# Experts' outputs summed into the residual in DRAM by GpSimd's accumulating scatters, and the residual's SBUF place lent to weight loads

## The chip, the cores and the metric

One core of a Trainium2 chip runs the whole kernel. The metric is device time in microseconds (us) of one launch, the median of the runs; lower is better. The engines are TensorE (PE, with its weight loads PEld), VectorE (DVE), ScalarE (ACT), GpSimd (POOL) and SyncE (SP). SP, ACT and POOL issue DMAs; the DMA engines, sixteen for this core, move the bytes for all three.

## The reference

Two transformer blocks on 512 tokens of width 1024. The first ends in a mixture of 32 experts, two per token, then an RMS norm; the second begins with a layer norm and two mixer and feed-forward layers.

```python
def first_block(x, ...):                       # x: 512 tokens x 1024
    x = x + mixer_layer(rmsnorm(x, norm_mix), ...)
    h = rmsnorm(x, norm_ffn)
    x = x + hier_moe(h, ...)                   # 2 of 32 experts per token
    return rmsnorm(x, norm_final)

# hier_moe, per assignment (token, expert e, weight w): 512 * 2 = 1024 of them
gate, up = split(tok @ w_gate_up[e], 2)        # 1024 x 512
y[token] += w * ((silu(gate) * up) @ w_down[e])  # 256 x 1024

def second_block(x, ...):
    h = layer_norm(x, ln_in_g, ln_in_b)
    for l in range(2): ...                     # mixer, then SwiGLU of width 2816
```

The change is in how `x + hier_moe(h)` is summed, and in the memory that holds `x` meanwhile.

## The kernel before, in words

Five programs, one per engine, are written out by hand and meet through semaphores; nothing reorders them. The residual of the first block, `X1` (four tiles of 128 tokens by 1024, 16 KB per partition), is finished by `merged` (L1649) at the end of the first block's mixer, semaphore `mg_x1` counting half tiles. The route stage then makes the normed tokens `XN2`, and `store_normed` (L1724) writes its four tiles to the DRAM tensor `H2`, all four from ACT's queue (`scalar_route`). POOL gathers each expert's token rows from `H2` once all four have landed.

**Weights.** Each expert takes three 1 MB loads ("pairs" of 512 KB chunks): two of `w_gate_up`, one of `w_down`; 96 loads in all. `load_chunks` (L449) issues them from SP in the order of use, into 16 places of 8 KB per partition listed in `PAIRS` (L140). The first 16 loads wait only for the place's earlier tenant: `w_used` of the last product of the mixer for the places 16 to 29 (`RING`), and so on. From the 17th on, a load waits until PE has used the load that held its place 16 loads ago.

**Experts.** PE runs for each expert the transposes of its up to 64 tokens (L2041), gate and up (L2054), the transpose of the activated rows (L2066) and down (L2079). ACT copies the result from PSUM to one of two buffers `YS` (L2130; `mo_y`), once the scatter that read that buffer two experts ago has landed (`ys0`, `ys1`). POOL then scatters the rows to the DRAM tensor `Y2` (L2174), which has one place for each of the 1024 assignments. POOL's order is: gather of expert c+3, scatter of expert c-1, next c. Gathers and scatters skip the slots that hold no token.

**Final.** When all scatters have landed and ACT has passed the (here unused) branch for crowded experts (semaphore `over`), ACT loads the first half of `Y2` and SP the second, 512 KB per tile into `YA`. DVE adds the two halves (L2342), adds the sum to `X1` (L2344), multiplies by the gain (L2355) and takes the layer norm's statistics. Between the experts' weights and this, SP issues the three broadcast gains (`sync_gains`) and the first four chunks of the second block's weights (`mix0`).

The crowded-expert branch (`over`, more than 64 tokens for one expert) is compiled but runs no round with these inputs. The functions that the diff touches:

Of the kernel before, what the change touches and what calls it, by code (L numbers as in the profile page):

```python
# [135 lines left out]


SINGLES = [(0,), (1,), (2,), (3,)]
TAIL, GATED, RING, MERGED, GAINS = 4, 10, 16, 22, 30
PAIRS = [(4, 5), (6, 7), (8, 9), (30, 31), (10, 11), (12, 13), (14, 15), (0, 1), (2, 3), (16, 17), (18, 19), (20, 21), (22, 23), (24, 25), (26, 27), (28, 29)]  # L140

# [33 lines left out]
def build_program(nc, io):  # L175
    with ExitStack() as ctx:
# [1 line left out]


        goes_on = {  # L180
# [5 lines left out]
            "m_s": ("at_s", 96), "m_m": ("at_m", 96), "m_x": ("at_x", 96), "m_r": ("at_r", 48), "m_t": ("at_t", 96), "m_h": ("at_h", 48),  # L186
            "m_l": ("at_l", 48), "m_pv": ("at_pv", 48), "tr_v": ("at_p", 96), "tr_h1": ("aq_dup", 5), "jb_mm": ("aq_tr", 13),
            "jb_hi": ("aq_hi", 0), "jb_lo": ("aq_lo", 13), "m_o": ("at_oh", 8), "qk0_h": ("at_ol", 8), "qk0_l": ("cq_tr", 4),
# [24 lines left out]
        def at(name, n=0):  # L213

            return sem(name), goes_on.get(name, (name, 0))[1] + n
# [6 lines left out]
        Y2 = nc.dram_tensor("s_y2", [2 * S, D], F32).ap()  # L222
# [5 lines left out]
        for cell, a, m in ((20, "at_s", "m_s"), (22, "at_m", "m_m"), (24, "at_x", "m_x"), (26, "at_r", "m_r"), (18, "at_t", "m_t"), (16, "at_h", "m_h"), (28, "at_l", "m_l"), (30, "at_p", "tr_v")):  # L228
            goes_on[f"w_raw{cell}"] = (a, ATT[a])
            goes_on[m] = (a, ATT[a] + 16 * landed[cell])  # L230

        def halved_by(i):

# [137 lines left out]
        M.pos = ring0  # L371
        raw2 += [M.f(2, 1024) for _ in range(3)] + late2[3:7] + [gains]
        assert M.pos <= FX
        raw += [x[:, i, :] for x in raw2[2:] for i in range(2)]
        M.pos = M.size - 3072
        gF, gL, bL = M.f(1024), M.f(1024), M.f(1024)
# [72 lines left out]
        def load_chunks(e, first, end):  # L449
            for i, cells, before in LOADS:  # L450
                if not first <= i < end:
                    continue
                if before in WHOLE:
                    e.wait_ge(*at("w_used", before + 1))
                elif before is not None:
                    e.wait_ge(*at("w_lo", halved_by(before)))
                elif RING <= cells[0] < GAINS:
                    e.wait_ge(*at("w_used", CH["up0"]))
                elif GATED <= cells[0] < RING:
                    e.wait_ge(*at("mg_v", 40))  # L460
                elif cells[0] >= TAIL:
                    e.wait_ge(*at("w_used", CH["wout"]))
                if len(cells) == 1:
                    e.dma_start(view(raw[cells[0]], i), chunks[i][0]).then_inc(sem(f"w_raw{cells[0]}"), 16)
                else:
                    _, a, b = chunks[i]
                    d = raw2[cells[0] // 2].rearrange("p a b -> p (a b)").rearrange("p (a b) -> p a b", a=2 * a)
                    e.dma_start(d, twins[i]).then_inc(sem(f"w_raw{cells[0]}"), 16)
# [1255 lines left out]
        def store_normed(e, t):  # L1724

            e.wait_ge(*(at("n2_xn", t + 1) if t < 3 else at("n2_x3", 1)))
            e.dma_start(H2[t * P:t * P + P, :], XN2[t]).then_inc(normed_stored(t)[0], 16)

        def scalar_route(e):
            for t in range(NT):  # L1730
                scalar_square(e, 0, t)
            for t in range(3):
                scalar_square(e, 1, t)
            scalar_normed_turn(e, 0)
            scalar_normed_turn(e, 1)
# [293 lines left out]
        def table(k, n, c):  # L2029
            return bass.IndirectOffsetOnAxis(TBI[0:n, k, c:c + 1].bitcast(U32), 0)  # L2030
# [123 lines left out]
        def gpsimd_experts(e):  # L2154
            def gather(c):
                i = c % 2
                if c >= 2:
                    e.wait_ge(*at("mo_tt", c - 1))
                e.indirect_dma_start(XG[i][0:CAP, :], None, H2, table(0, CAP, c), bounds_check=S - 1, oob_is_err=False).then_inc(sem(f"xg{i}"), 16)

            e.wait_ge(*at("table", 1))
            e.wait_ge(*at("xgz", 2))
            for t in range(NT):
                e.wait_ge(*normed_stored(t))
            gather(0)
            gather(1)
            gather(2)
            for c in range(NEXP + 1):
                if c + 3 < NEXP:
                    gather(c + 3)  # L2170
                if c > 0:
                    d, i = c - 1, (c - 1) % 2
                    e.wait_ge(*at("mo_y", 2 * d + 2))
                    e.indirect_dma_start(Y2, table(1, CAP, d), YS[i][0:CAP, :], None, bounds_check=2 * S - 1, oob_is_err=False).then_inc(sem(f"ys{i}"), 16)  # L2174


        wg_rows = io["w_gate_up"].rearrange("e k n -> (e k) n")
# [87 lines left out]
        def gpsimd_over(e, j):  # L2265
            c = NEXP + j
            e.indirect_dma_start(XG[0], None, H2, table(0, P, c), bounds_check=S - 1, oob_is_err=False).then_inc(sem("ov_in"), 16)
            for s in range(6):
                if s >= 2:
                    e.wait_ge(*at("ov_wl", 6 * j + s - 1))  # L2270
                if s < 4:
                    for kk in range(2):
                        k = 2 * s + kk
                        e.indirect_dma_start(OW[s % 2][:, kk, :], None, wg_rows,
                                             bass.IndirectOffsetOnAxis(OIi[:, j, k:k + 1].bitcast(U32), 0)).then_inc(sem(f"ov_w{s % 2}"), 16)
                else:
# [3 lines left out]
            e.indirect_dma_start(Y2, table(1, P, c), YS[0][:, :], None, bounds_check=2 * S - 1, oob_is_err=False).then_inc(sem("ov_out"), 16)  # L2280


        def sync_gains(e):
# [3 lines left out]
            e.dma_start(gL, io["ln_in_g_2"].partition_broadcast(P)).then_inc(sem("gL"), 16)  # L2287
            e.dma_start(bL, io["ln_in_b_2"].partition_broadcast(P)).then_inc(sem("gL"), 16)

        def sync_final(e):  # L2290
            e.wait_ge(*at("over", 1))
            added_up(e)
            for t in range(NT):
                e.dma_start(YA[2 * t + 1], Y2[S + t * P:S + t * P + P, :]).then_inc(sem(f"ya{2 * t + 1}"), 16)

        def tensor_final(e):
            def turn(t):
# [6 lines left out]

        def scalar_final(e):
            e.drain().then_inc(sem("over"), 1)
            added_up(e)
            for t in range(NT):
                e.dma_start(YA[2 * t], Y2[t * P:t * P + P, :]).then_inc(sem(f"ya{2 * t}"), 16)
# [26 lines left out]
        def vector_final(e):  # L2336
            for i in range(7):
                if i < 4:
                    x, y = YA[2 * i], YA[2 * i + 1]
# [4 lines left out]
                    e.tensor_tensor(X1[:, i, :], X1[:, i, :], x, ALU.add).then_inc(sem("f_sum"), 1)  # L2344
                if 0 <= i - 1 < 4:
                    ln_shift(e, 0, i - 1)
                if 0 <= i - 3 < 4:
# [834 lines left out]
```

## Time and profile before

| | |
|---|---|
| median of 3 runs | 1973.11 us (1971.68 to 1976.06) |
| the profiled execution's own time | 1973.69 us |
| its span, first to last instruction | 1972.4 us |
| PE busy | 1825.4 us (93%) |
| DVE, ACT, POOL busy | 978.2, 760.7, 407.5 us |
| DMA | 264.42 MB, mean 134 GB/s |
| granted TensorE clock | 0.971 of full |

How to read it: the busy shares are means over the whole program. The change lies in one stretch, about 435 to 775 us of the span: the end of the mixer, the route, the experts, and the sum after them. That stretch has limits of its own, and there the views by window, the chain of waits and the engines' timelines count, not the whole span's shares.

### The profile page before, as it was taken

How to read it: one execution, taken by the hardware profiler on the slowest of the kernel's cores; microseconds unless marked ns; L12 is line 12 of the kernel's file. 1: busy time of each engine (PE TensorE's matmuls, PEld its weight loads, DVE VectorE, ACT ScalarE, POOL GpSimd, SP SyncE). 2: the span in 40 equal slices, each digit the busy share in tenths (PEclk: the TensorE clock that was granted, in tenths of full speed). 3: DMA queues.
4: the chain of work that ended last, by engine and by line, in shares of the span. 5: the costliest groups of instructions: out<-in, count | busy, mean ns of one | idle time of the engine just before them, and what ended most of it. 6: DMA issues, size and time to landing. Idle time of an engine off the chain costs nothing.

```text
span 1972.4 us, 26603 instructions
## 1 busy us (share of the span) xinstructions
PE 1825.4 (93%) x10396; PEld 1443.2 (73%) x10396; DVE 978.2 (50%) x1919; ACT 760.7 (39%) x1392; POOL 407.5 (21%) x450
## 2 busy tenths in 40 slices
PE   7999999996998764998999999999998999999997
PEld 6888777785554434776888888888776788888886
DVE  4558776663311006968464333235878464333234
ACT  3344476321443333566253232214565352323221
POOL 1019155102222211233011111000134011111001
PEclk9999999996999996998999999999998999999999
DMA  4344300576999993221233333232211233332321
GB/s 161 86 114 129 97 2 2 168 294 235 382 387 402 392 346 119 74 65 44 87 96 106 97 96 97 97 98 81 76 60 48 76 106 98 100 100 88 106 97 53
DMA packets 134884, 264.42 MB, mean 134 GB/s; under 512 B 11617, under 2 KB 92129, under 8 KB 122465
## 3 DMA queue, kind: packets, MB, share of 16 engines
q1 hardware_dynamic: 116752, 229.92, 33.9%
q10 hardware_dynamic: 12880, 24.33, 3.6%
q0 software_dynamic: 5120, 8.40, 1.3%
q8 instruction: 85, 1.39, 0.3%
q14 instruction: 47, 0.38, 0.1%
HBM read 254.22 MB, written 16.78 MB: 137 GB/s over the span
## 4 chain that ended last, share of the span: by engine, by line
PE 54%; DMA 10%; DVE 8%; issue 2%; ACT 1%; POOL 1%; PEld 1%; PEldq 0%; POOLq 0%; ACTq 0%; DVEq 0%; SPq 0%
PE b L507 15%; PE b L509 15%; PE b L508 15%; DMA m<-in_w_gate_up 6%; PE b L2054 3%; PE b L2607 2%; DMA m<-in_w_down 1%; DVE m L2782 1%; PE b L2079 1%; PE b L2589 1%; PE b L2575 1%; DMA m<-in_w_in 1%; DVE m L715 1%; DMA s_h<-m 1%; DVE m L657 1%
## 5 line engine op out<-in xcount | busy, mean ns | idle before, releaser
L507 PE MATMUL b<-m,m 128*128 128x512 f32 (+3 forms) x2060 | 777.2, 377 | 9.8 <-DVE m L2536 4.6
L508 PE MATMUL b<-m,m 128*128 128x512 f32 (+3 forms) x2060 | 768.9, 373 | 0.0
L509 PE MATMUL b<-m,m 128*128 128x512 f32 (+3 forms) x2060 | 768.6, 373 | 0.0
L493 DVE TENSOR_TENSOR m<-m,m 128x1024 fp32r<-128x1024 f32 (+1 forms) x212 | 278.6, 1320 | 480.3 <-ACT m L483 479.6
L507 PEld LDWEIGHTS b<-m,m 128*128 128x128 f32 x2060 | 390.2, 189 | 83.9 <-issue 6.0
L509 PEld LDWEIGHTS b<-m,m 128*128 128x128 f32 x2060 | 390.0, 189 | 66.2
L508 PEld LDWEIGHTS b<-m,m 128*128 128x128 f32 x2060 | 390.4, 189 | 63.9
L483 ACT ACTIVATE m<-m 128x1024 fp32r<-128x1024 f32 (+1 forms) x236 | 245.9, 1047 | 469.7 <-PE b L509 441.0
L3037 POOL TENSOR_TENSOR m<-m,m 128x512 fp32r<-128x512 f32 x44 | 71.2, 1641 | 417.3 <-ACT m L2983 417.3
L2054 PE MATMUL b<-m,m 128*64 128x256 f32 x1024 | 126.3, 389 | 26.4 <-DMA m<-in_w_gate_up 24.8
L2054 PEld LDWEIGHTS b<-m,m 128*64 128x64 f32 x1024 | 73.4, 139 | 77.5 <-issue 38.3
L2139 DVE SCALAR_TENSOR_TENSOR m<-m,m,b 64x256 f32<-64x256 f32 x32 | 15.4, 482 | 213.0 <-ACT m L2121 213.0
L2682 ACT ACTIVATE m<-m,m 128x512 f32<-128x512 f32 x128 | 91.0, 713 | 65.2 <-DVE m L2782 65.2
L2823 POOL TENSOR_TENSOR m<-m,m 128x1024 fp32r<-128x1024 f32 x24 | 61.5, 2561 | 170.6 <-PE b L2575 170.6
L2782 DVE CUSTOM_DVE_ANT_0 m<-b,m 128x512 f32<-128x512 f32 x128 | 80.5, 684 | 15.5 <-PE b L2575 15.5
L703 POOL TENSOR_TENSOR m<-m,m 128x1 f32<-128x1 f32 x20 | 16.4, 822 | 331.1 <-DVE m L699 301.9
L601 PE MATMUL b<-m,m 128*128 128x128 f32 x160 | 26.6, 320 | 48.9 <-ACT m L2319 34.1
L2079 PE MATMUL b<-m,m 128*64 128x512 f32 x256 | 62.0, 603 | 9.5 <-DMA m<-in_w_down 8.0
L2983 ACT ACTIVATE m<-m 128x512 fp32r<-128x512 f32 x44 | 27.8, 632 | 96.5 <-DVE m L3003 95.5
L601 PEld LDWEIGHTS b<-m,m 128*128 128x128 f32 x160 | 22.0, 165 | 54.2 <-ACT m L2319 36.2
L2130 ACT ACTIVATE m<-b 64x512 f32<-64x512 f32 x64 | 37.9, 593 | 51.6 <-PE b L2079 50.9
L3003 DVE TENSOR_TENSOR m<-b,m 128x512 f32<-128x512 f32 x44 | 30.2, 692 | 51.8 <-PE b L509 51.8
(341 smaller groups left out, 1905.4 us busy)
## 6 DMA issues: line engine op xcount, KB each, us to landing
m<-in_w_gate_up SPq DMA_DIRECT2D x64, 1024.0 KB
m<-in_w_gu SPq DMA_DIRECT2D x88, 512.0 KB, 4.3
m<-in_w_down SPq DMA_DIRECT2D x32, 1024.0 KB
m<-in_w_in SPq DMA_DIRECT2D x48, 512.0 KB, 3.9
m<-in_w_down SPq DMA_DIRECT2D x44, 512.0 KB, 3.7
m<-in_w_in SPq DMA_DIRECT2D x20, 448.0 KB, 4.4
m<-in_w_o SPq DMA_DIRECT2D x16, 512.0 KB, 3.9
s_gt<-m ACTq DMA_DIRECT2D x16, 256.0 KB, 2.2
```

Source lines behind the costliest of these rows:

```text
L483: e.activation(flat(whi[HX[i]], i), flat(raw[cell], i), ACT.Copy).then_inc(sem("w_hi"), 1)
L493: e.tensor_tensor(flat(wlo[HX[i]], i), flat(raw[RX[i][0]], i), fr(flat(whi[HX[i]], i)), ALU.subtract).then_inc(sem("w_lo"), 1)
L507: e.matmul(out, xh, yh, start=start, stop=False, skip_group_check=True)
L508: e.matmul(out, xh, yl, start=False, stop=False, skip_group_check=True)
L509: return e.matmul(out, xl, yh, start=False, stop=stop, skip_group_check=True)
L601: m = e.transpose(bank[b][:, k * P:k * P + P], src[:, (4 * g + k) * P:(4 * g + k + 1) * P], ident)
L2054: m = e.matmul(bank[i][CAP * h:CAP * h + CAP, 0:256], XT[i][:, k, :], w[:, kk, 256 * h:256 * h + 256], start=k == 0, stop=k == 7, skip_gro ...
L2079: m = e.matmul(bank[2 + i][CAP * h:CAP * h + CAP, :], AT[i][:, f, :], w[:, 0, 512 * h:512 * h + 512], start=f == 0, stop=f == 1, skip_grou ...
L2682: e.activation(x, x, ACT.Exp, bias=sm2[:, 0, 4 * s + j:4 * s + j + 1], scale=-1.0, accum_out=sm2[:, 2, 4 * s + j:4 * s + j + 1]).then_inc( ...
L2782: e.tensor_tensor_reduce(EE[s % 2][j], lb(l)[j][:, :], m, 2.0 ** -(h + 1), 3e38, ALU.add, ALU.min, sm2[:, 0, w:w + 1]).then_inc(sem("m_m"), 1)
L2823: e.tensor_tensor(flat(wlo[HX[i]], i), flat(raw[RX[i][0]], i), fr(flat(whi[HX[i]], i)), ALU.subtract).then_inc(sem("w_lo"), 1)
L3037: e.tensor_tensor(FAl[:, k, :], UP[f], fr(FAh[:, k, :]), ALU.subtract).then_inc(sem("ff_l"), 1)
```

## The change

Three parts, with what each drags along.

1. **The sum moves to DRAM.** SP stores the finished `X1` to a new DRAM tensor `X1D` (`sync_keep`, semaphore `kept`) and fills another, `YL`, with zeros (`zero`). Experts 0 to 30 are scattered into `X1D` with `compute_op=ALU.add`; two such adds may meet in a row, so each waits until the one before has landed (`ys` of the other buffer). Expert 31 is scattered, without add and without that wait, into `YL`. At the end SP loads `X1D` back to `X1` and `YL` to `YA`, tile by tile, eight loads on one queue; ACT's four loads of `Y2` and DVE's four additions L2342 are gone.
2. **The residual's place holds weights.** Two more places (32 and 34, `STATE`) lie on `X1`; `PAIRS` has 18 entries. They wait until `X1` is stored and its other readers are done.
3. **Order on SP.** The stores stand ahead of the ring's loads; the store of the fourth `H2` tile moves from ACT to SP, behind three ring loads; the `mix0` chunks now come before the gains, since with 18 places the gains' memory is held by weights until load 94 of 96 is used.

```diff
-TAIL, GATED, RING, MERGED, GAINS = 4, 10, 16, 22, 30
-PAIRS = [(4, 5), ..., (28, 29)]
+TAIL, GATED, RING, MERGED, GAINS, STATE = 4, 10, 16, 22, 30, 32
+PAIRS = [(4, 5), ..., (28, 29), (32, 33), (34, 35)]
...
+        raw2 += [X1[:, 2 * i:2 * i + 2, :] for i in range(2)]
...  (load_chunks)
+                elif cells[0] >= STATE:
+                    e.wait_ge(*at("kept", 64))
+                    e.wait_ge(*at("n2_x", 8))
+                    e.wait_ge(*at("rms_sq", 12))
...  (scalar_route)
-            store_normed(e, 3)
...  (gpsimd_experts)
-                    e.indirect_dma_start(Y2, table(1, CAP, d), YS[i][0:CAP, :], None, bounds_check=2 * S - 1, ...)
+                    if d == 0:
+                        e.wait_ge(*at("kept", 64))
+                        e.wait_ge(*at("zero", 64))
+                    if d < NEXP - 1:
+                        if d > 0:
+                            e.wait_ge(*at(f"ys{1 - i}", 16 * ((d - 1) // 2 + 1)))
+                        e.indirect_dma_start(X1D, table(0, CAP, d), YS[i][0:CAP, :], None, ..., compute_op=ALU.add)
+                    else:
+                        e.indirect_dma_start(YL, table(0, CAP, d), YS[i][0:CAP, :], None, ...)
...
+        def sync_keep(e):
+            for t in range(NT):
+                e.wait_ge(*at("mg_x1", 4 + t + 1))
+                e.dma_start(X1D[t * P:t * P + P, :], X1[:, t, :]).then_inc(sem("kept"), 16)
+            e.wait_ge(*at("const", 8))
+            for t in range(NT):
+                e.dma_start(YL[...].rearrange("p (r n) -> p r n", r=4), zeros.unsqueeze(1).broadcast_to([P, 4, 256])).then_inc(sem("zero"), 16)
...  (sync_final)
-                e.dma_start(YA[2 * t + 1], Y2[S + t * P:S + t * P + P, :])
+                e.dma_start(X1[:, t, :], X1D[t * P:t * P + P, :])
+                e.dma_start(YA[2 * t + 1], YL[t * P:t * P + P, :])
...  (scalar_final)
-            added_up(e)
-            for t in range(NT):
-                e.dma_start(YA[2 * t], Y2[t * P:t * P + P, :])
...  (vector_final)
-                    e.tensor_tensor(x, x, y, ALU.add).then_inc(sem("f_pair"), 1)
-                    e.wait_ge(*at("f_pair", i + 1))
-                    e.tensor_tensor(X1[:, i, :], X1[:, i, :], x, ALU.add)
+                    e.tensor_tensor(X1[:, i, :], X1[:, i, :], y, ALU.add)
...  (sync_program)
-            load_chunks(e, 0, CH["mix0"])
+            load_chunks(e, 0, ring)
+            sync_keep(e)
+            load_chunks(e, ring, ring + 6)
+            store_normed(e, 3)
+            load_chunks(e, ring + 6, CH["mix0"])
+            load_chunks(e, CH["mix0"], CH["mix0"] + RAW)
             sync_gains(e)
-            load_chunks(e, CH["mix0"], CH["mix0"] + RAW)
             sync_final(e)
```

**SP between the mixer and the first expert.** Before, from the first ring load to the first load that waits for a used weight (`m_198` to `m_137` are ring places, `m_194` the first place used again):

```order
L468 DMA m_198<-in_w_gate_up 128x2048 [waits s_w_used]
L468 DMA m_199<-in_w_down 128x2048 [waits s_w_used]
L468 DMA m_200<-in_w_gate_up 128x2048 [waits s_w_used]
L468 DMA m_134<-in_w_gate_up 128x2048 [waits s_w_used]
L468 DMA m_135<-in_w_down 128x2048 [waits s_w_used]
L468 DMA m_136<-in_w_gate_up 128x2048 [waits s_w_used]
L468 DMA m_137<-in_w_gate_up 128x2048 [waits s_w_used]
L468 DMA m_194<-in_w_down 128x2048 [waits s_w_used]
```

The same place after the change (`m_127` is `X1`, `m_51` the zeros, `m_150` the fourth tile of `XN2`, `s_x` is `X1D`):

```order
L2310 DMA s_x<-m_127 128x1024 [waits s_mg_x1] x4
L2313 DMA s_yl<-m_51 512x1x256 [waits s_const]
L2313 DMA s_yl<-m_51 512x1x256 x3
L478 DMA m_198<-in_w_gate_up 128x2048 [waits s_w_used]
L478 DMA m_199<-in_w_down 128x2048 [waits s_w_used]
L478 DMA m_200<-in_w_gate_up 128x2048 [waits s_w_used]
L1737 DMA s_h<-m_150 128x1024 [waits s_n2_x3]
L478 DMA m_134<-in_w_gate_up 128x2048 [waits s_w_used]
L478 DMA m_135<-in_w_down 128x2048 [waits s_w_used]
L478 DMA m_136<-in_w_gate_up 128x2048 [waits s_w_used]
L478 DMA m_137<-in_w_gate_up 128x2048 [waits s_w_used]
L478 DMA m_127<-in_w_down 128x2048 [waits s_rms_sq,s_n2_x,s_x0]
```

Eight stores of 512 KB and one of `H2` have come in front of or between the seven ring loads, and two loads (the second, of `w_gate_up`, follows the last row) go to `X1`'s place before the first that waits for a used weight.

**POOL in the experts' loop.** Before, gathers (`m_147`, `m_148`) and scatters (from `m_149`, `m_150`) in turn; `s_cp_hid` is the semaphore that carries `mo_y`, `s_cp_tr` carries `mo_tt`:

```order
L2174 DMA s_y<-m_149,m_172 1024x1024 [waits s_cp_hid]
L2159 DMA m_148<-s_h,m_172 64x1024 [waits s_cp_tr]
L2174 DMA s_y<-m_150,m_172 1024x1024 [waits s_cp_hid]
L2159 DMA m_147<-s_h,m_172 64x1024 [waits s_cp_tr]
L2174 DMA s_y<-m_149,m_172 1024x1024 [waits s_cp_hid]
```

After the change (`s_x0` and `s_x1` carry `kept` and `zero`):

```order
L2189 DMA s_x<-m_149,m_172 512x1024 [waits s_x1,s_x0,s_cp_hid]
L2168 DMA m_148<-s_h,m_172 64x1024 [waits s_cp_tr]
L2189 DMA s_x<-m_150,m_172 512x1024 [waits s_ys0,s_cp_hid]
L2168 DMA m_147<-s_h,m_172 64x1024 [waits s_cp_tr]
L2189 DMA s_x<-m_149,m_172 512x1024 [waits s_ys1,s_cp_hid]
```

The order is the same; each scatter after the first now also waits for the landing of the one before it, and the gathers queue behind that wait.

**DVE in the final sum.** Before, the first tile (`m_216`, `m_217` are its two `YA` buffers):

```order
L2342 TENSOR_TENSOR m_216<-m_216,m_217 128x1024 [waits s_x1,s_x0]
L2344 TENSOR_TENSOR m_127<-m_127,m_216 128x1024 [waits s_f_pair]
L2355 TENSOR_TENSOR m_217<-m_127,m_201 128x1024 [waits s_pos,s_f_sum]
L2329 BN_STATS m_205<-m_217 128x6 [waits s_f_xn]
L2329 BN_STATS m_205<-m_217 128x6
```

After the change:

```order
L2365 TENSOR_TENSOR m_127<-m_127,m_217 128x1024 [waits s_x1,s_x0]
L2376 TENSOR_TENSOR m_217<-m_127,m_201 128x1024 [waits s_pos,s_f_sum]
L2352 BN_STATS m_205<-m_217 128x6 [waits s_f_xn]
L2352 BN_STATS m_205<-m_217 128x6
L2354 BN_AGGR m_205<-m_205 128x2 [waits s_ln_c]
```

One of the two additions per tile is gone, four in all.

## Rows read from the trace of the kernel before

**Rows 1.** The page: the software queue's share, and DMA in 40 slices.

```profile
DMA  4344300576999993221233333232211233332321
GB/s 161 86 114 129 97 2 2 168 294 235 382 387 402 392 346 119 74 65 44 87 96 106 97 96 97 97 98 81 76 60 48 76 106 98 100 100 88 106 97 53
...
q0 software_dynamic: 5120, 8.40, 1.3%
```

**Rows 2.** Chain of waits, experts' end and final: start us, us, what.

```profile
558.95 34.75 DMA m<-in_w_gate_up
...
635.92 61.47 DMA m<-in_w_gate_up x2
697.38 27.64 DMA m<-in_w_down
725.03 13.97 DMA m<-in_w_in
...
739.84 2.43 issue
...
742.49 4.79 DMA m<-s_y
```

**Rows 3.** Windows: us, then PE, PEld, DVE, ACT, POOL, PEclk, DMA share, GB/s.

```profile
420.00:440.00 20.00, 20.00 (x90) 16.44 (x89) 11.71 (x13) 6.36 (x13) 0.00 (x0) 1.00 0.99 414
440.00:455.00 15.00, 14.72 (x93) 12.85 (x92) 6.75 (x13) 2.42 (x6) 2.45 (x3) 1.00 0.02 10
...
480.00:488.00 8.00, 5.42 (x28) 3.36 (x30) 0.00 (x0) 1.88 (x2) 1.00 (x2) 0.50 0.17 48
491.00:557.00 66.00, 65.79 (x518) 35.81 (x518) 18.91 (x72) 27.02 (x51) 18.65 (x20) 1.00 1.01 383
557.00:726.00 169.00, 136.42 (x1028) 75.00 (x1030) 15.14 (x68) 53.96 (x101) 36.13 (x39) 1.00 1.01 394
```

**Rows 4.** POOL's timeline, the first and the last scatters: start, us, instruction, idle before.

```profile
499.88 0.94 POOL L2174 DMA_INDIRECT s_y<-m,m  x1 [2.23 <-ACT m L2130]
...
506.25 0.92 POOL L2174 DMA_INDIRECT s_y<-m,m  x1 [2.19 <-ACT m L2130]
...
731.57 0.89 POOL L2174 DMA_INDIRECT s_y<-m,m  x1 [7.16 <-ACT m L2130]
735.12 0.89 POOL L2174 DMA_INDIRECT s_y<-m,m  x1 [2.66 <-ACT m L2130]
```

**Rows 5.** ACT's timeline: the copy ahead of the first scatter.

```profile
497.86 1.21 ACT L2130 ACTIVATE m<-b 64x512 f32<-64x512 f32 x2 [1.28 <-PE b L2079]
```

**Rows 6.** SP's waits, 735 to 745 us: us, times, longest.

```profile
SPq L2186 <- DMA s_y<-m,m: 8.5, 1, 8.5
SPq L2294 <- ACTq L2306: 1.7, 1, 1.7
```

**Rows 7.** SP's timeline: the last free places, and the first used again.

```profile
457.44 0.99 SPq L468 DMA_DIRECT2D m<-in_w_gate_up  x2
487.42 0.33 SPq L468 DMA_DIRECT2D m<-in_w_down  x1
```

**Rows 8.** Chain of waits, the route's end.

```profile
464.44 12.14 DMA s_h<-m
...
477.57 4.28 DMA m<-s_h,m
```

**Rows 9.** DVE's timeline: third and fourth residual tiles finished.

```profile
444.59 0.69 DVE L1653 TENSOR_TENSOR m<-b,m 128x512 f32<-128x512 f32 x1 [2.25 <-PE b L509]
...
454.58 0.69 DVE L1653 TENSOR_TENSOR m<-b,m 128x512 f32<-128x512 f32 x1 [4.88 <-PE b L509]
```

**Rows 10.** DVE's timeline in the final sum, first and last of four tiles.

```profile
747.30 1.23 DVE L2342 TENSOR_TENSOR m<-m,m 128x1024 f32<-128x1024 f32 x1 [5.97 <-DMA m<-s_y]
748.56 1.23 DVE L2344 TENSOR_TENSOR m<-m,m 128x1024 f32<-128x1024 f32 x1
...
763.57 1.23 DVE L2342 TENSOR_TENSOR m<-m,m 128x1024 f32<-128x1024 f32 x1
```

More of the change, by code:

```diff
@@ L138 @@
 SINGLES = [(0,), (1,), (2,), (3,)]
-TAIL, GATED, RING, MERGED, GAINS = 4, 10, 16, 22, 30
-PAIRS = [(4, 5), (6, 7), (8, 9), (30, 31), (10, 11), (12, 13), (14, 15), (0, 1), (2, 3), (16, 17), (18, 19), (20, 21), (22, 23), (24, 25), (26, 27), (28, 29)]
+TAIL, GATED, RING, MERGED, GAINS, STATE = 4, 10, 16, 22, 30, 32
+PAIRS = [(4, 5), (6, 7), (8, 9), (30, 31), (10, 11), (12, 13), (14, 15), (0, 1), (2, 3), (16, 17), (18, 19), (20, 21), (22, 23), (24, 25), (26, 27), (28, 29), (32, 33), (34, 35)]
 def raw_places(n, first, end):
@@ L221, in build_program @@
         GT = nc.dram_tensor("s_gt", [16, P, S], F32).ap()
-        Y2 = nc.dram_tensor("s_y2", [2 * S, D], F32).ap()
+        X1D = nc.dram_tensor("s_x1", [S, D], F32).ap()
+        YL = nc.dram_tensor("s_yl", [S, D], F32).ap()
         chunks, CH, twins = weight_chunks(io)
@@ L230, in build_program @@
             goes_on[m] = (a, ATT[a] + 16 * landed[cell])
+        for cell, load, reload in ((STATE, "x2", "ya2"), (STATE + 2, "x3", "ya3")):
+            goes_on[f"w_raw{cell}"] = (load, 16)
+            goes_on[reload] = (load, 16 + 16 * landed[cell])
         def halved_by(i):
@@ L2173, in gpsimd_experts @@
                     e.wait_ge(*at("mo_y", 2 * d + 2))
-                    e.indirect_dma_start(Y2, table(1, CAP, d), YS[i][0:CAP, :], None, bounds_check=2 * S - 1, oob_is_err=False).then_inc(sem(f"ys{i}"), 16)
+                    if d == 0:
[4 more added lines that the diff above has]
+                            e.wait_ge(*at(f"ys{1 - i}", 16 * ((d - 1) // 2 + 1)))
+                        e.indirect_dma_start(X1D, table(0, CAP, d), YS[i][0:CAP, :], None, bounds_check=S - 1, oob_is_err=False, compute_op=ALU.add).then_inc(sem(f"ys{i}"), 16)
+                    else:
+                        e.indirect_dma_start(YL, table(0, CAP, d), YS[i][0:CAP, :], None, bounds_check=S - 1, oob_is_err=False).then_inc(sem(f"ys{i}"), 16)
         wg_rows = io["w_gate_up"].rearrange("e k n -> (e k) n")
@@ L2279, in gpsimd_over @@
             e.wait_ge(*at("ov_y", 2 * j + 2))
-            e.indirect_dma_start(Y2, table(1, P, c), YS[0][:, :], None, bounds_check=2 * S - 1, oob_is_err=False).then_inc(sem("ov_out"), 16)
+            e.indirect_dma_start(X1D, table(0, P, c), YS[0][:, :], None, bounds_check=S - 1, oob_is_err=False, compute_op=ALU.add).then_inc(sem("ov_out"), 16)
         def sync_gains(e):
@@ L2288, in sync_gains @@
             e.dma_start(bL, io["ln_in_b_2"].partition_broadcast(P)).then_inc(sem("gL"), 16)
+        def sync_keep(e):
[4 more added lines that the diff above has]
+            for t in range(NT):
+                e.dma_start(YL[t * P:t * P + P, :].rearrange("p (r n) -> p r n", r=4), zeros.unsqueeze(1).broadcast_to([P, 4, 256])).then_inc(sem("zero"), 16)
         def sync_final(e):
@@ L2293, in sync_final @@
             for t in range(NT):
-                e.dma_start(YA[2 * t + 1], Y2[S + t * P:S + t * P + P, :]).then_inc(sem(f"ya{2 * t + 1}"), 16)
+                e.dma_start(X1[:, t, :], X1D[t * P:t * P + P, :]).then_inc(sem(f"ya{2 * t}"), 16)
+                e.dma_start(YA[2 * t + 1], YL[t * P:t * P + P, :]).then_inc(sem(f"ya{2 * t + 1}"), 16)
         def tensor_final(e):
@@ L2306, in scalar_final @@
             e.drain().then_inc(sem("over"), 1)
-            added_up(e)
-            for t in range(NT):
-                e.dma_start(YA[2 * t], Y2[t * P:t * P + P, :]).then_inc(sem(f"ya{2 * t}"), 16)
             e.dma_start(LNT, io["c_lnT"]).then_inc(sem("lnT"), 16)
@@ L2338, in vector_final @@
                 if i < 4:
-                    x, y = YA[2 * i], YA[2 * i + 1]
+                    y = YA[2 * i + 1]
                     e.wait_ge(*at(f"ya{2 * i}", 16))
                     e.wait_ge(*at(f"ya{2 * i + 1}", 16))
-                    e.tensor_tensor(x, x, y, ALU.add).then_inc(sem("f_pair"), 1)
-                    e.wait_ge(*at("f_pair", i + 1))
-                    e.tensor_tensor(X1[:, i, :], X1[:, i, :], x, ALU.add).then_inc(sem("f_sum"), 1)
+                    e.tensor_tensor(X1[:, i, :], X1[:, i, :], y, ALU.add).then_inc(sem("f_sum"), 1)
                 if 0 <= i - 1 < 4:
@@ L3115, in sync_program @@
             sync_norm1(e)
-            load_chunks(e, 0, CH["mix0"])
+            ring = CH["up0"] + 2 * PAIRS.index((RING, RING + 1))
+            load_chunks(e, 0, ring)
[4 more added lines that the diff above has]
+            load_chunks(e, CH["mix0"], CH["mix0"] + RAW)
             sync_gains(e)
-            load_chunks(e, CH["mix0"], CH["mix0"] + RAW)
             sync_final(e)
```

4 rows, old and new, of the table goes_on are left out of this document.

## The prediction

> **What bounds the kernel now.** I read the slices first, then the chain of waits, then a table by window, and last the timelines of the engines that the change touches. The slices show one stretch, the 9th to the 15th slice, in which DMA is at or near full for most of the time, at 380 to 400 GB/s [rows 1]: the experts' weights. The chain says from where that binds. Up to 557 us it runs on PE; from 558.95 us it is weight loads, and then the loads of the second block's first weights, up to 739 us [rows 2]. Scatter follows scatter at 6.37 us at first (499.88, 506.25) and arrives at 7.72 us on average over the thirty steps from 499.88 to 731.57 [rows 4]. So PE first eats what was loaded ahead and then waits for DMA. The table by window shows DMA's own books: share 0.99 at 420 to 440, 0.02 at 440 to 455 (the places are full or still held), 0.17 at 480 to 488, and 1.01 from 491 to 726 [rows 3]. A load is therefore worth its bytes wherever DMA is busy, and nothing in the two gaps. Behind the experts a second limit follows: a serial tail of the last scatter, the loads of the sum (4.79 us) and DVE's additions tile by tile [rows 2, 10].
>
> All terms are worked out against the profiled execution, 1973.69 us (span 1972.4); the median is 0.6 us lower.
>
> **The change part by part.** *Traffic before the first expert.* The residual's store is 2.10 MB. Three of its four tiles are finished by 445.3 us, in the gap of 440 to 455, and go there for nothing; the fourth is finished at 455.3 [rows 3, 9]. The zeros (2.10 MB) stand behind it on SP. So 0.52 + 2.10 = 2.62 MB comes into the busy stretch: at 394 GB/s 6.7 us, ahead of the ring's loads. Against it stands the gap of 480 to 488, which is idle for 0.83 of 8 us, 6.6 us: there the 16 places were full, and the 17th load had to wait until 487.42 [rows 3, 7]. The sixteenth load now ends about when PE frees the first place, and the two new places keep DMA busy for another 5.3 us (2.10 MB) at a time when before it was busy as well. I take 0 us for stores and places together, from -1 (a shorter restart) to +5 (zeros are copied in pieces of 256 elements, and at half the rate they cost 5.3 us more). The fourth tile of `H2` moves behind this on SP's queue: 5.8 MB from 455.3 us on, with the other three tiles (1.57 MB) beside it, is 18.7 us, so it lands at about 476 to 478, against 464.44 + 12.14 = 476.6 before [rows 8]. Four ring loads wait behind it on SP, but the queue has work until after that. A start of the experts up to 2 us later is hidden: DMA has loads for free places until about 492.7 us; beyond 5 us each us of delay costs one.
>
> *The adds.* There are 1024 assignments; 8.40 MB on the software queue is 1024 gathered and 1024 scattered rows of 4 KB [rows 1], so empty slots move nothing. An add has to read the row that it adds to: about 992 rows (31 of 32 experts), 4.06 MB. No row of before shows an accumulating DMA, so I bound it. Below: 0, if the read lies beside the row's write. At the stream's rate: 4.06 MB at 394 GB/s, 10.3 us. Above: as dear as a whole row of the software queue. From 491 to 726 us 66 x 383 + 169 x 394 = 91.9 MB moved in 235 us; with weights alone it is 414 GB/s [rows 3], by which 91.9 MB takes 222 us. The 8.2 MB of gathers and scatters in it cost their own 20 us and the 13 us lost, 33 us for 2048 rows, and 992 such rows are 16 us. I take 13, half way between the last two: the extra read is a read of 4 KB on that queue, but without a write or a row of its own. All of it falls where DMA's share is 1.01, so nothing hides it.
>
> The Trainium skill weighs in against this change: "Collectives: The Full Stack", in "The bandwidth ceiling: the fold count and why AG ≠ RS ≠ AR", says that an add in the DMA engines reads two sources and gets half the rate of a copy (1.93 measured there). No run here has shown it yet; by that rule the adds cost the upper 16 us, and the sum below would be 1983.0.
>
> *The waits between adds.* POOL's next gather queues behind the waiting scatter, and PE's transposes of three experts later wait for that gather; ACT's copy also waits for its buffer's scatter. One link of this chain is the landing of an add plus POOL's restart, 0.81 us (the copy ends at 497.86 + 1.21 = 499.07, the scatter starts at 499.88) [rows 4, 5]. The first add comes at about 501.9, and DMA alone would put expert 30's at 731.57 + 13 = 744.6; thirty links of 8.09 us fit, so a landing of up to 7.3 us is hidden. A plain landing is 4.3 us for a gather on idle engines [rows 8] and 5.5 us for the last scatter: SP's wait for it ends 1.7 us before ACT's signal at 742.3 us, at 740.6, after an issue at 735.12 [rows 2, 4, 6]. Under full load it is not shown; it is under two periods (12.7 us), since ACT's copies keep their pace of 6.37 us. I take the hidden end: 0.
>
> *The tail.* Before, SP had all scatters at 740.6 and waited 1.7 us more for ACT, which was held by the `mix0` chunks that landed behind the gains (739.0) and by its own 2.43 us to the signal [rows 2, 6]. The chunks now come before 1.57 MB of gains (4 us), so ACT is ready first: -1.7 us, from -1.7 to 0. The gains are still there in time: the first use is at 749.8 [rows 10]. The 4.19 MB read back is as much as before, on one queue instead of two; the first two tiles are 1.05 MB, 2.7 us at 394 GB/s, inside the old 4.79. Expert 31's plain scatter waits for nothing new on its way. Four additions L2342 leave DVE's chain, 4 x 1.24 us (the first two starts of the pair are 747.30 and 748.56, and the last is still on the chain at 763.57) [rows 10]: -5.0 us. What is late next is DVE itself, about 4.2 us per tile against 2.7 us of DMA.
>
> Sum: 0 + 13 - 1.7 - 5.0 = +6.3; 1973.69 + 6.3 = 1980.0 us.
>
> **The rivals.** *The adds' reads cost nothing, and it is faster.* For it: a copy reads and writes at once, and a scatter's row reads SBUF, so the DRAM read may use a side that has room. Against it: DMA's share is above 1 in that whole stretch, and software rows already cost more than their bytes. Then 0 - 1.7 - 5.0 = -6.7: 1967.0 us.
>
> *The chain of adds sets the pace, and it is much slower.* Place: POOL's wait for the landing, from the first add to the thirtieth. It decides from a landing of 7.3 us on, and each 0.1 us more costs 3 us. For it: a scatter beside a full stream may already be close to that, and four more reads of 4 KB per engine come on top. Against it: 5.5 us for the last scatter. With a landing of 8.0 us a link is 8.8, the last add comes at 501.9 + 264.3 = 766.2 instead of 744.6: +21.6 on the forecast, 2001.6 us.
>
> *About no change.* The reads cost half their bytes' time, 5 us, and the tail gives 6.7: 1972.0 us.
>
> **How the numbers follow.** The forecast, 1980.0, gets 0.38; its own range is 1975 to 1986 (10.3 to 16 us for the reads, the stores' +5 seldom). The free reads get 0.30, the chain 0.22, no change 0.10. About 0.2% (3.9 us) is what a measurement of this kernel can tell from no change. Faster by more: the free reads and a little of the last case, 0.32. Within: most of the last case and the forecast's lower edge, 0.18. Slower: 0.50. The range reaches to 1966 on the side of free reads and to 2003 on that of the chain; a landing far over 8 us is left out.
>
> **What would show it.** Right: in the profile after, DMA's share is 1 without the gap before the first expert; the stretch from the first to the thirtieth scatter is some 10 to 15 us longer than 231.7; POOL's wait before a scatter still ends with ACT's copy in the later experts; ACT's signal comes before the last scatter's landing; DVE's four tiles take about 19.5 us from the first addition to the last statistics instead of 24. The reads' price is read from the rate in the saturated windows. Wrong: POOL waits for the landing of the scatter before at most experts and DMA's share falls under 1 (the chain); or the thirty steps take no longer than before (free reads); or the first load into a used place now waits, because the fourth tile of `H2` lands far after 478.

## The result, and the profile after

| | us |
|---|---|
| after, median of 4 runs | 1993.69 (1989.36 to 1996.79) |
| before, median of 4 runs beside them | 1972.65 (1971.68 to 1976.06) |
| ratio | 1.0109, 95% interval 1.0094 to 1.0124: slower |
| the profiled execution of after, its span | 1996.79, 1995.5 |

The forecast was 1980.0; the time is 13.7 us above it, inside the stated range of 1966 to 2003 and outside the forecast's own of 1975 to 1986, and it is most of the way to the chain rival's 2001.6. The profiled execution is the slowest of the four, 3 us above their median, so its span shows a little more than the 21 us of the medians: the two spans differ by 23.1 us. Read off at the scatters, that is: the first scatter +6.40 (499.88 to 506.28), the thirty links to expert 30's +25.8, the step to expert 31's -1.3, and everything behind expert 31's scatter -7.8.

POOL's timeline of after answers to [rows 4]: start, us, instruction, idle before it and what ended it.

```profile
506.28 1.50 POOL L2189 DMA_INDIRECT s_x<-m,m  x1 [2.24 <-ACT m L2139]
509.52 0.96 POOL L2168 DMA_INDIRECT m<-s_h,m  x1 [1.74 <-PE b L2050]
516.13 1.41 POOL L2189 DMA_INDIRECT s_x<-m,m  x1 [5.65 <-DMA s_x<-m,m]
517.84 0.95 POOL L2168 DMA_INDIRECT m<-s_h,m  x1 [0.30 <-issue]
525.37 1.41 POOL L2189 DMA_INDIRECT s_x<-m,m  x1 [6.58 <-ACT m L2139]
527.09 0.95 POOL L2168 DMA_INDIRECT m<-s_h,m  x1 [0.30 <-issue]
533.44 1.42 POOL L2189 DMA_INDIRECT s_x<-m,m  x1 [5.40 <-ACT m L2139]
...
763.79 1.40 POOL L2189 DMA_INDIRECT s_x<-m,m  x1 [2.92 <-DMA s_x<-m,m]
766.04 0.94 POOL L2191 DMA_INDIRECT s_yl<-m,m  x1 [0.86 <-ACT m L2139]
```

The thirty links take 257.5 us, 8.58 each, where they took 7.72. Each gather now starts 0.30 us after the scatter that it was queued behind. The releaser "ACT m L2139" is not what it seems: that copy is of a later expert, and the same landing releases it. ACT's timeline shows it: the copy waits for the scatter of 525.37 and starts with POOL's next scatter close behind.

```profile
532.68 1.21 ACT L2139 ACTIVATE m<-b 64x512 f32<-64x512 f32 x2 [4.19 <-DMA s_x<-m,m]
```

The chain of waits from 435 to 800 us says the same by durations (start us, us, what), from the fourth `H2` tile on:

```profile
465.83 14.25 DMA s_h<-m
480.21 0.60 issue
481.07 7.96 DMA m<-s_h,m
...
506.28 9.00 DMA s_x<-m,m
515.40 0.52 issue
516.13 8.39 DMA s_x<-m,m
524.61 0.60 ACT m L2139
525.37 7.23 DMA s_x<-m,m
```

From 500 us on the chain was weights and PE [rows 2]; now it is landing, POOL's restart, landing. A landing of 7.2 to 9.0 us plus about 0.75 makes the link. What PE waits for decides the case. PE's waits in 557 to 760 us of after (us in total, times, longest):

```profile
PE b L2050 <- DMA m<-s_h,m: 30.5, 18, 2.8
PE b L2088 <- ACT m L2124: 1.2, 1, 1.2
```

and of before in 557 to 735:

```profile
PE b L2054 <- DMA m<-in_w_gate_up: 24.8, 31, 1.1
PE b L2079 <- DMA m<-in_w_down: 8.0, 11, 1.4
```

PE waited for weights before; after, it waits for token rows, held up on POOL behind the wait for the add, and in this stretch never for a weight. DMA's books do not show that. The windows of after (columns as in [rows 3]):

```profile
440.00:455.00 15.00, 14.72 (x83) 12.67 (x82) 5.95 (x11) 2.42 (x6) 2.45 (x3) 0.89 0.22 90
480.00:488.00 8.00, 0.00 (x0) 0.00 (x0) 0.00 (x0) 0.00 (x0) 2.21 (x2) 0.50 1.02 392
491.00:557.00 66.00, 60.19 (x452) 32.46 (x454) 15.72 (x58) 22.23 (x41) 17.29 (x15) 0.95 1.01 369
557.00:726.00 169.00, 141.54 (x990) 73.69 (x986) 16.39 (x79) 50.51 (x99) 45.66 (x39) 0.91 1.02 384
726.00:742.00 16.00, 14.20 (x100) 7.46 (x100) 0.96 (x2) 3.69 (x8) 4.03 (x4) 0.89 0.63 191
742.00:760.00 18.00, 8.94 (x64) 4.14 (x60) 0.96 (x2) 5.73 (x12) 3.35 (x3) 0.92 0.58 159
```

Share is 1.02 to 726 us: with 18 places the loads can run six experts ahead, and there was a free one to fill. Only from 726 on does it fall, while the chain still runs to 763.8. The gap at 480 to 488 is filled (0.17 to 1.02), as forecast, but PE does nothing in it: the experts start later. The granted clock is lower as well: 0.91 in 557 to 726, a mean between its levels of 1.2 and 2.4 GHz, where it was 1.00 before. PE has idle time to spare there, 30 us of waits for rows, so its clock does not set the pace. The adds' reads are in no count of bytes. The page gives

```profile
q0 software_dynamic: 5120, 8.40, 1.8%
...
HBM read 254.22 MB, written 20.97 MB: 138 GB/s over the span
```

The queue has the packets and megabytes of [rows 1], but its packets take 1.8% of the engines' span instead of 1.3%.

The final, DVE's timeline (answers to [rows 10]):

```profile
776.14 1.23 DVE L2365 TENSOR_TENSOR m<-m,m 128x1024 f32<-128x1024 f32 x1 [6.41 <-DMA m<-s_yl]
777.40 1.23 DVE L2376 TENSOR_TENSOR m<-m,m 128x1024 f32<-128x1024 f32 x1
...
782.00 0.21 DVE L717 TENSOR_SCALAR m<-m 128x1 f32<-128x1 f32 x1 [0.47 <-POOL m L713]
782.13 1.22 DVE L2376 TENSOR_TENSOR m<-m,m 128x1024 f32<-128x1024 f32 x1
...
796.95 0.21 DVE L717 TENSOR_SCALAR m<-m 128x1 f32<-128x1 f32 x1 [0.66 <-POOL m L713]
```

From the first addition to the last L717's start are 20.8 us; before it was 24.3 (747.30 to 771.56).

### The profile page after: what moved, and what is told of

Same layout as the page of the kernel before. It is cut to its first block, busy times and chain, and to the rows that moved or that the text cites. A ratio compares the mean times of both kernels' runs of the same rounds, so it can differ in the third digit from the quotient of the medians.

```text
span 1995.5 us, 26639 instructions
## 1 busy us (share of the span) xinstructions
PE 1839.5 (92%) x10396; PEld 1445.2 (72%) x10396; DVE 973.2 (49%) x1915; ACT 757.3 (38%) x1392; POOL 422.2 (21%) x450
## 4 chain that ended last, share of the span: by engine, by line
PE 70%; DMA 13%; DVE 8%; ACT 3%; issue 3%; POOL 1%; PEld 1%; SPq 0%; PEldq 0%; POOLq 0%; ACTq 0%; DVEq 0%
PE b L517 20%; PE b L518 20%; PE b L519 20%; DMA s_x<-m,m 11%; PE b L2628 1%; DVE m L2803 1%; PE b L1444 1%; PE b L1487 1%; PE b L1476 1%; PE b L2610 1%; ACT m L2139 1%; PE b L2596 1%; DMA m<-s_h,m 1%; DMA s_h<-m 1%; DVE m L725 1%
## 5 line engine op out<-in xcount | busy, mean ns | idle before, releaser
L517 PEld LDWEIGHTS b<-m,m 128*128 128x128 f32 x2060 | 389.8, 189 | 83.7 <-issue 6.4
L519 PEld LDWEIGHTS b<-m,m 128*128 128x128 f32 x2060 | 389.5, 189 | 66.5
L518 PEld LDWEIGHTS b<-m,m 128*128 128x128 f32 x2060 | 390.0, 189 | 63.8
L2063 PEld LDWEIGHTS b<-m,m 128*64 128x64 f32 x1024 | 73.5, 143 | 56.2 <-issue 25.8
L2139 ACT ACTIVATE m<-b 64x512 f32<-64x512 f32 x64 | 37.9, 592 | 152.3 <-DMA s_x<-m,m 137.9
L2088 PE MATMUL b<-m,m 128*64 128x512 f32 x256 | 77.0, 732 | 8.2 <-ACT m L2124 8.2
L2189 POOL DMA_INDIRECT s_x<-m,m x31 | 43.8, 1414 | 181.7 <-ACT m L2139 173.1
L2050 PE MATMUL b<-m,m 64*128 64x64 f32 x256 | 24.6, 242 | 47.1 <-DMA m<-s_h,m 47.1
## 6 DMA issues: line engine op xcount, KB each, us to landing
m<-in_w_down SPq DMA_DIRECT2D x32, 1024.0 KB, 25.8
```

What stands on the lines that cost most here:

```text
L517: e.matmul(out, xh, yh, start=start, stop=False, skip_group_check=True)
L518: e.matmul(out, xh, yl, start=False, stop=False, skip_group_check=True)
L519: return e.matmul(out, xl, yh, start=False, stop=stop, skip_group_check=True)
L2063: m = e.matmul(bank[i][CAP * h:CAP * h + CAP, 0:256], XT[i][:, k, :], w[:, kk, 256 * h:256 * h + 256], start=k == 0, stop=k == 7, skip_gro ...
L2088: m = e.matmul(bank[2 + i][CAP * h:CAP * h + CAP, :], AT[i][:, f, :], w[:, 0, 512 * h:512 * h + 512], start=f == 0, stop=f == 1, skip_grou ...
L2139: e.activation(YS[i][0:CAP, 512 * h:512 * h + 512], bank[2 + i][CAP * h:CAP * h + CAP, :], ACT.Copy).then_inc(sem("mo_y"), 1)
```

## The experiments

Three explanations were open. **A:** the chain of adds paces the experts. **B:** the adds' reads take time from the weight stream. **C:** the stores ahead of the first expert, with its later start, are what is lost. "Before" in each line is before's median in the same batch.

**Two sums, no chain.** Even experts add into the residual's copy, odd ones into the zeroed buffer; a scatter's neighbour never shares its buffer, and the scatter two back has landed before ACT may refill the row buffer.

```diff
-                    if d < NEXP - 1:
-                        if d > 0:
-                            e.wait_ge(*at(f"ys{1 - i}", ...))
-                        e.indirect_dma_start(X1D, ..., compute_op=ALU.add)
-                    else:
-                        e.indirect_dma_start(YL, ...)
+                    e.indirect_dma_start((X1D, YL)[i], ..., compute_op=ALU.add)
```

> The changed kernel, with the odd experts' rows added into the zeroed YL instead of X1D: all 32 scatters add, same bytes, but two adds in a row never meet, so POOL no longer waits for the scatter just before (the one two experts earlier has landed when ACT's buffer is free). Theory A, the chain of adds: the pace of 8.58 us per scatter falls to what DMA and PE allow, about 7.7, and 1993.7 falls by 20 to 28 us, to 1966 to 1974. Theory B, the adds' reads slow the weight stream: nothing in the traffic has changed, 1989 to 1996.

Measured: 1982.56 (before 1973.97), ratio 1.0041 [1.0024, 1.0059]. That is between the two expectations, so neither theory holds alone. With the same adds (one more, expert 31's) and the same bytes, 13 us of the 21 are gone by the ratios (11 by the medians). PE's waits in 557 to 760 us turn back to weights:

```profile
PE b L2063 <- DMA m<-in_w_gate_up: 35.0, 33, 1.8
PE b L2088 <- DMA m<-in_w_down: 4.7, 10, 0.7
```

The scatters' starts show where the chain costs: its thirty links take 19 us more than these. The first eight links take 51.0 us here, as before, and 71.0 in after; the other twenty-two take 8.52 us each here and 8.48 in after. The chain loses its time while PE could still use weights that were loaded ahead, and then goes at the pace of the stream. Behind the thirtieth link after wins some 5 us back, in the profiled executions.

**The chain without adds.** The waits stay, the scatters are plain writes (the sum with the row's former content is left out).

```diff
-..., oob_is_err=False, compute_op=ALU.add).then_inc(sem(f"ys{i}"), 16)
+..., oob_is_err=False).then_inc(sem(f"ys{i}"), 16)
```

> The changed kernel with plain writes in place of the adds of experts 0 to 30, the waits kept; it leaves out the sum (a later expert's row replaces an earlier one). Theory A splits: if the wait for a landing is the cost as such, a plain landing under load is nearly as long as an add's (7.76 us median) and the time stays within 8 us of the changed kernel, 1985 to 1994; if the add is what makes the landing long, it falls by 20 us and more, to about 1970. Theory B: the 4 MB of reads go, 1993.7 - 13 = 1981, with the scatters still 8.6 us apart in the early part.

Measured: 1973.43, ratio 0.9993 [0.9981, 1.0006]: no slower than before. POOL's timeline and the chain of waits around 600 us:

```profile
593.68 0.92 POOL L2189 DMA_INDIRECT s_x<-m,m  x1 [6.84 <-ACT m L2139]
...
601.16 0.92 POOL L2189 DMA_INDIRECT s_x<-m,m  x1 [5.31 <-ACT m L2139]
```

```profile
593.68 6.63 DMA s_x<-m,m
...
601.16 6.54 DMA s_x<-m,m
```

The chain is there, with links of about 7.4 us here, and over all thirty links 7.81 on average, hardly more than before's 7.72. It does hold the start back: its first eight links take 64.8 us, where before took 51.0. But DMA goes on loading meanwhile (share 1.01 in 491 to 557), and the other twenty-two links take 7.70 us each, where before waits for weights and takes 8.21: most of the loss is won back. PE waits partly for rows, partly for weights:

```profile
PE b L2050 <- DMA m<-s_h,m: 15.3, 10, 2.5
PE b L2063 <- DMA m<-in_w_gate_up: 7.2, 7, 1.9
```

So the wait alone costs next to nothing. The landings make the difference: their median is 7.3 us before 557 us and 6.6 after it, against 8.1 and 7.7 in after. A chain with adds, at 8.48 us a link in its later part, has no room to win its first loss back. The granted clock is low here too, and no time is lost, which speaks against the clock as the cause:

```profile
557.00:700.00 143.00, 127.62 (x934) 67.70 (x930) 14.85 (x72) 47.26 (x90) 33.48 (x36) 0.94 1.02 389
```

**Neither chain nor adds.** Both edits together (the sum is left out as above).

> As e1_two_sums but with plain writes, so neither the wait nor the adds' reads; it leaves out the sums. Against e1_two_sums it is the price of the adds' reads by themselves. Theory A: within 5 us of e1_two_sums, about 1966 to 1970. Theory B: 10 to 16 us under e1_two_sums.

Measured: 1970.76, ratio 0.9988 [0.9977, 0.9999]. Against the two sums of the same batch the adds alone are worth 11.8 us by the medians (10.5 by the ratios). Against the chain without adds, the chain alone is worth 2.7 us by the medians, with intervals that overlap. The windows of both show where, first two sums, then this kernel:

```profile
491.00:557.00 66.00, 65.31 (x503) 35.59 (x500) 17.63 (x65) 25.48 (x48) 21.02 (x18) 0.97 1.02 364
557.00:700.00 143.00, 114.30 (x864) 62.97 (x866) 14.94 (x71) 45.61 (x85) 41.37 (x35) 1.00 1.02 385
```

```profile
491.00:557.00 66.00, 65.31 (x522) 35.83 (x520) 18.37 (x69) 26.87 (x50) 17.84 (x20) 1.00 1.02 381
557.00:700.00 143.00, 118.95 (x902) 65.27 (x900) 14.59 (x69) 47.04 (x88) 33.23 (x36) 1.00 1.02 395
```

At one and the same share the counted bytes fall by 17 GB/s in the first window, 1.12 MB in 66 us. Eight adds are issued in it, one every 6.4 us from 506.30, and their reads are 8 x 0.131 = 1.05 MB. In the second window it is 10 GB/s, 1.43 MB in 143 us, for 18 adds with 2.36 MB. So the uncounted reads displace counted bytes, between six tenths of their own size and all of it by these two windows. A second sign is the share of the engines' span that the software queue's packets take: 1.8% in every kernel with adds, 1.3% in every kernel without, at the same megabytes. That is about 10 us of all sixteen engines, to within 2 us of rounding. POOL's longer hold per add (1.41 us instead of 0.92) is not the price: from 557 us on PE waits for no token row in either kernel, and for weights 39.7 us with the adds and 30.7 without.

**Stores earlier, chain kept.** The zeros are stored ahead of the residual, in the gap, and the fourth `H2` tile goes from ACT again.

```diff
         def sync_keep(e):
+            (the four stores of zeros first)
             for t in range(NT):
                 e.wait_ge(*at("mg_x1", 4 + t + 1))
...
+            store_normed(e, 3)   # scalar_route; taken out of sync_program
```

> The changed kernel with the zeros stored ahead of the residual, in DMA's gap at 440 to 455 us, and the fourth tile of H2 stored from ACT again; the waits between adds stay. In the changed kernel the first scatter comes 6.4 us later than before. Theory A: the chain hides nothing, so a start that is 3 to 6 us earlier is 3 to 6 us off the whole, 1988 to 1991. Theory B: the stream is the bound and the start is hidden, 1992 to 1995.

Measured: 1993.16, ratio 1.0087 [1.0058, 1.0116]; not told apart from after, and the interval covers both expectations. The first scatter comes 2.1 us earlier and the gather ahead of it is as slow as before:

```profile
477.81 7.93 DMA m<-s_h,m
504.18 8.69 DMA s_x<-m,m
```

The edit took back only 2.1 of the 6.4 us, so the run says little of the rest of C; what the stores cost without the chain is the next question.

**Two sums and early stores.** The same edit on the two sums.

> Two sums without the chain of waits (even experts' adds into the residual's copy, odd experts' into the zeroed buffer), and the zeros are stored first, the fourth H2 tile from ScalarE. Theory B/C, every byte in the busy stretch counts: 2.1 MB of zeros go to the gap at 440 to 455 us, 2.1 MB at 394 GB/s is 5.3 us less than the two sums with late stores (1982.6): about 1977. Rival, the stores are hidden by the two added places: 1982.6, although the first scatter comes 2 us earlier (504 instead of 506).

Measured: 1977.38 (before 1971.97), ratio 1.0030 [1.0020, 1.0041]. The median is where "every byte counts" put it, but the interval overlaps that of the two sums with late stores; the gain of about 2 us by the ratios (5 by the medians) is likely, not settled. The two kernels without adds say the same (0.9971 with early stores, the last experiment here, against 0.9988, 3.4 us; these intervals overlap too).

**Two sums without the lent place.** `PAIRS` has 16 entries again.

> Two sums, but the residual's place is not lent: 16 places for weight loads as before the change. If the two places are worth the bytes that they take in ahead of the first expert (2.1 MB at 394 GB/s): 5.3 us slower than the two sums with 18 places (1982.6), about 1988, and the gap of DMA at 480 to 488 us is there again. If they are worth nothing, because the stores fill that gap anyway or the stream is paced by the bytes between the first expert and the last: 1982.6.

Measured: 1986.42, ratio 1.0076 [1.0061, 1.0090], slower than with 18 places (ratio apart by 0.0035, 7 us; medians 4 us). The expected gap is there too, though not at 480 to 488, where the share is 1.01. The stores have moved it back:

```profile
491.00:557.00 66.00, 63.82 (x489) 35.54 (x490) 15.93 (x58) 25.21 (x46) 20.97 (x18) 0.94 0.91 330
```

In stretches of 4 us from 488 to 500 the share is 0.84, 0.12 and 0.38, so 6.6 us stand idle, as at 480 to 488 before; with 18 places the two sums have 1.00, 0.96 and 0.99 there. That fits the loss of 4 to 7 us. The first scatter of this execution was late as well, at 510.15 instead of 506.30, and how much of the loss lies in that the run does not tell.

**Before, with the `mix0` chunks ahead of the gains.**

```diff
+            load_chunks(e, CH["mix0"], CH["mix0"] + RAW)
             sync_gains(e)
-            load_chunks(e, CH["mix0"], CH["mix0"] + RAW)
```

> The kernel before with one line moved: the mix0 chunks are issued ahead of the three gains on SP. If the term -1.7 us of the tail is real (ScalarE's signal no longer the last): 1.7 us faster than before, 1971.4 where before is 1973.1, and SP's wait for ScalarE is gone. Rival: the gains then land late and VectorE waits for them, or the landing of the last scatter had no slack: no change, 1973.1.

Measured: 1972.25 (before 1971.97), ratio 1.0001 [0.9990, 1.0011]. SP's wait for ACT is gone, and its wait for the landing is 1.0 us longer than in [rows 6]:

```profile
SPq L2186 <- DMA s_y<-m,m: 9.5, 1, 9.5
```

No gain is seen; 1.7 us would be 0.9991, at the interval's very edge, and is not excluded.

**The same, with three pair additions on POOL.**

```diff
+                if t < 3:   # gpsimd_final, ahead of ln_root(e, 0, t)
+                    x, y = YA[2 * t + 2], YA[2 * t + 3]
...
+                    e.tensor_tensor(x, x, y, ALU.add).then_inc(sem("f_pair"), 1)
```

> The kernel before with the same line moved, and with three of VectorE's four pair additions given to GpSimd: what the change wanted of the tail, without its adds. If VectorE's own work sets the final's pace: 3 x 1.24 = 3.7 us less on top of the order's 1.7, about 1967.7. Rival, GpSimd becomes the pace of the final (an addition of 128x1024 beside its 1.5 us step of the layer norm per tile, and beside VectorE on one memory): no gain or a loss over the order alone, 1971 to 1975.

Measured: 1975.79, ratio 1.0019 [1.0010, 1.0029]: slower. POOL's pace is not the reason: it stands idle for 2.9 us before its next step of the layer norm. DVE's multiplication waits inside its own time while POOL adds (POOL's timeline, then DVE's):

```profile
754.29 2.34 POOL L2368 TENSOR_TENSOR m<-m,m 128x1024 f32<-128x1024 f32 x1
759.56 1.46 POOL L703 TENSOR_TENSOR m<-m,m 128x1 f32<-128x1 f32 x1 [2.93 <-DVE m L2334]
```

```profile
749.18 1.22 DVE L2356 TENSOR_TENSOR m<-m,m 128x1024 f32<-128x1024 f32 x1
...
754.47 3.25 DVE L2356 TENSOR_TENSOR m<-m,m 128x1024 f32<-128x1024 f32 x1
```

**The place lent, without adds.** 18 places, plain scatters into `Y2`, no zeros, both additions on DVE; the residual is stored early and reloaded behind the last weights.

```diff
+        def sync_reload(e):
+            e.wait_ge(*at("w_used", last + 2))   # last load in X1's place
+            for t in range(NT):
+                e.dma_start(X1[:, t, :], X1D[...]).then_inc(sem("xr"), 16)
```

> The residual's place lent to weights (18 places), without adds and without zeros: plain scatters into one place per assignment, two additions per tile on VectorE as before the change, the residual stored early and loaded back behind the last weights, ahead of the end of the scatters. Theory B/C, the stream is paid by its bytes: 2.1 MB more taken in ahead of the first expert, 1.57 of the 2.1 MB stored go to the gap at 440 to 455: 5.3 - 1.3 = 4 us faster than before (1972.0), 1968. Rival, the gap at 480 to 488 was no loss or the reload delays the final: 1972 or up to 5 us more, 1977.

Measured: 1973.41 (before 1973.15), ratio 1.0003 [0.9993, 1.0014]. The last scatter comes at 734.75, no earlier than before (735.12), although the links take 7.59 us instead of 7.72, because the first one came at 503.6. Then the reload is in the way of the sum's loads (8.18 us instead of 4.79 [rows 2]):

```profile
734.75 7.22 DMA s_y<-m,m
742.07 8.18 DMA m<-s_y
```

So the place with its own store and reload buys nothing here.

**Two sums, early stores, no adds** (the sum is left out).

> The two sums with early stores (1977.4), but with plain writes in place of the adds, so later rows overwrite earlier ones: the sum of an expert's rows with the residual and with each other is left out. Theory B, the adds' reads of 4.06 MB cost the stream's rate wherever the stream is full: 10 to 12 us less, 1965.4 to 1967.4. Rival, with the early stores the stream has slack and the reads cost little: 1974 or more.

Measured: 1967.51 (before 1973.15), ratio 0.9971 [0.9962, 0.9980]. Against the same kernel with adds, 9.9 us by the medians and 11.6 by the ratios: B's price a second time. No kernel that forms the whole sum was faster than before.

## Why the prediction was right and wrong, by its steps

The time lies in the stated range only because that range reached out to the chain rival, which had a chance of 0.22. The forecast's own mechanism, reads that slow the stream and a chain that stays hidden, is half of what happened, and its own range was missed.

**The waits between adds, 0: the step that failed.** The mechanism was in the text, as the rival, with its place and its point of decision (a landing of 7.3 us), and that point was about right: plain landings (median 6.6 us in the full stretch after 557) are as good as hidden, adds' landings (median 7.7, up to 9.0 in all) are not. The point was worked out on the average link, though: the chain loses its time in the first eight links, where PE had gone at 6.4 us a step, and with adds it never wins it back. What failed was the choice between the ends. The two rows it leaned on, 5.5 us for the last scatter and 4.3 for the first gather, were both landings on emptying or idle engines; the wait stands in the full stretch. The price is 11 to 13 us over the same adds without the chain. The rival's own sum is 4.8 us above the profiled 1996.79. Its link of 8.8 us was 8.58, 6.8 us less over thirty; its first add came 4.4 us later than it assumed; and behind the last add 9.1 us were saved where it took over the forecast's 6.7. Its four more reads per engine would be the 64 slots of an expert; with 32 rows in them on average it is two.

**The adds' reads, 13 us: confirmed in kind, a little high in size.** 9.9 to 11.8 us in two pairs of kernels; the lower of the two estimates between which the forecast chose, 10.3 at the stream's rate, was the better one. The Trainium skill's rule in "Collectives: The Full Stack" ("The bandwidth ceiling: the fold count and why AG ≠ RS ≠ AR"), by which an add gets half a copy's rate, is not decided by these runs. The Trainium skill finds it there for the ring steps of a collective. The prediction made 16 us of it, and those did not come; but they rest on its estimate that 992 plain rows take 16 us, which no run tests. At the stream's rate the plain rows would take 10.3 us, and as much again for the adds agrees with the 9.9 to 11.8. The two terms add up when they are taken in turn: -3.2 us for the kernel with neither, +11.8 for the adds, +11 to 13 for the chain over them, which is about the 21 measured. The 25.8 us by which the thirty links grew hold both, so the adds must not be added to those.

**Traffic before the first expert, 0; a start up to 2 us later hidden: half right.** The places filled the gap. But the gap had served something: the experts' first gather. It landed in 4.28 us there [rows 8], and in 7.96 once weights ran beside it. The fourth `H2` tile landed at 480.1, not 476 to 478. Together the first scatter is 6.4 us late. The cover named, free places to load until 492.7, rests on the stream as the bound: in the kernel with neither chain nor adds the first scatter comes 2.75 us late and the last at 735.14, as before (735.12). That a chain that starts late also ends late is argued, not shown, since the run that started it 2.1 us earlier could not be told apart. All the terms beside reads and waits can be read from that same kernel: -3.2 us (-2.4 by the ratio), where the forecast had 0 - 6.7.

**The tail, -6.7: partly.** From expert 31's scatter to the fourth tile's turn on PE it is 32.5 us instead of 38.0, -5.5. The loads start 3.4 us sooner after the scatter, which lands in 3.52 us on engines that the chain has left half idle; the order of the loads, to which -1.7 was given, shows no gain by itself. The loads take 1.3 us longer (6.1 for 4.8). DVE gains 3.45, not 5.0: with one addition less per tile, POOL's step of the layer norm (1.50 us) becomes the next late thing, and DVE waits 0.44 to 0.47 us for it in three tiles where it did not wait before (the 0.66 of the fourth was 0.67 before). That is the answer to "what is late next" that the step did not look for. The other 2.3 us of the -7.8 lie behind the turn, in two single executions, and are not explained.

**What would show it.** "POOL waits for the landing at most experts" was the right sign of the chain, but it must not be read off the releaser's name: the trace names ACT's copy at 29 of 31 adds, which was the prediction's sign for being right, and ACT's copies themselves wait for a landing, 27 times. The thirty links are the plainer sign: 25.8 us longer, not 10 to 15. "DMA's share falls under 1" was a wrong one, since here the loads that ran ahead kept DMA full to 726 us while PE waited for something else.

## What to carry to other kernels

A completion wait inside a serial queue has to be priced by a landing from the stretch in which it will stand, and compared with the period of what paces that stretch; here one microsecond on the landing decided between 3 us at most and 11 to 13. Two destinations used in turn take such a chain away, here at no cost in bytes, since the second was filled with zeros and read back anyway. A gap that is gone from its window may stand in the next one, as with the sixteen places above. And a busy DMA queue says that there are places to fill, not that anyone waits: that is read from the waits of the engine that consumes.

## What the runs showed of the hardware

- An accumulating scatter keeps POOL 1.41 us where a plain one of the same rows takes 0.92, and lands about 1 us later in the full stream (median 7.7 against 6.6 us after 557, both with the chain).
- The row that an add reads appears neither in the queue's megabytes nor in the HBM counter; its price shows as counted rate lost at the same share (364 against 381 GB/s) and in the time of the queue's packets (1.8% against 1.3% of the span).
- A 128x1024 addition on POOL (2.34 us) stretched a DVE multiplication of that size beside it from 1.22 to 3.25 us. The Trainium skill, "SBUF — State Buffer", section "🔬 SBUF: two separate sides", says that the two engines share a port pair that one holds for its whole instruction; this trace agrees.
